# Scaled keys and a softmax in PSUM for the first attention of a two-block model

### What does this kernel compute?

```python
def causal_block_attention(q, k, v):
    ...
    scale = dq ** -0.5
    qb = q.reshape(b, nb, Q_BLOCK, h, dq).transpose(1, 0, 3, 2, 4)
    ...
    def one_block(args):
        q_blk, i = args
        sc = jnp.einsum('bhqd,bhkd->bhqk', q_blk, kt,
                        preferred_element_type=jnp.float32) * scale
        q_idx = i * Q_BLOCK + jnp.arange(Q_BLOCK)
        mask = k_idx[None, :] <= q_idx[:, None]
        p = jax.nn.softmax(jnp.where(mask, sc, -jnp.inf), axis=-1)
        return jnp.einsum('bhqk,bhkd->bhqd', p.astype(vt.dtype), vt)
...
        mod = c_act @ w_ada[l] + b_ada[l]
        sh1, sc1, gt1, sh2, sc2, gt2 = [m[:, None, :] for m in jnp.split(mod, 6, axis=-1)]
        h = x * (1.0 + sc1) + sh1
        ...
        y = jnp.concatenate([a, r], axis=-1) @ w_out[l]
        x = layer_norm(ALPHA * x + gt1 * y, ln1_g[l], ln1_b[l])
```

### What was edited?

The keys are multiplied by -96^-0.5 as ScalarE copies them out of PSUM, so that scores arrive negated and scaled. The mask of the second query tile is subtracted in place in PSUM, on the diagonal keys alone; its minima and exponentials read PSUM, and the exponentials write `Sb`. The transposed probabilities of the first four heads go to banks 4 and 5, those of the last four to 6 and 7, and ScalarE copies both key halves. VectorE takes the first tile's minima before `take(5)`. The product of chunk 9 goes to bank 5 and starts before the last copy to `PT`; `take(9)` stands before the copy to `mixT`.

```diff
--- before.py
+++ after.py
@@ -24,6 +24,7 @@
 QR, KVR, ROPE = 256, 128, 32
 MH, NOPE, MV = 8, 64, 64
 QK = NOPE + ROPE
+KSCALE = -QK ** -0.5
 RH, RDK, RDV = 4, 64, 128
 FF = 4096
 FT = FF // P
@@ -97,7 +98,7 @@
 PROJ_ORDER = (1, 0, 2, 3)
 UQ_BANK = (0, 1, 5, 6)
 KN_BANK = (7, 4)
-ADA_BANK = {4: 1, 5: 2, 6: 3, 7: 2, 8: 3, 9: 0, 10: 5, 11: 6}
+ADA_BANK = {4: 1, 5: 2, 6: 3, 7: 2, 8: 3, 9: 5, 10: 5, 11: 6}
 
 
 def ada_chunk(c):
@@ -2422,7 +2423,7 @@
                 pe.wait_ge(S.sm, part + 1)
                 for k in range(2):
                     for h in range(4 * part, 4 * part + 4):
-                        last = nc.tensor.transpose(psum[:, 4 + 2 * k + part, (h % 4) * P:(h % 4 + 1) * P],
+                        last = nc.tensor.transpose(psum[:, 4 + 2 * part + k, (h % 4) * P:(h % 4 + 1) * P],
                                                    Sb[:, h, k * P:(k + 1) * P], C("ident"))
             last.then_inc(S.p_tr, 1)
             pe.wait_ge(S.mod_ev, 3)
@@ -2440,8 +2441,9 @@
                                                ro[:, t, a * P:(a + 1) * P], C("ident"))
             last.then_inc(S.rg_mm, 1)
 
-            pe.wait_ge(S.p_ev, 3)
+            pe.wait_ge(S.p_ev, 2)
             ada(9)
+            pe.wait_ge(S.sm, 4)
             for h in range(MH):
                 r = slice(64 * (h % 2), 64 * (h % 2) + 64)
                 i = h // 2
@@ -2471,6 +2473,7 @@
                 return last
 
             w_out(0, 0, b_(4)).then_inc(S.yh, 1)
+            pe.wait_ge(S.mod_ev, 6)
             w_out(0, 1, b_(5)).then_inc(S.yh, 1)
             gate_rows(0, 16, 2)
             w_out(1, 0, b_(6)).then_inc(S.used, 1)
@@ -2642,9 +2645,10 @@
                 nc.scalar.copy(vN[:, t, :], b_(t)).then_inc(S.kn_ev, 1)
             for i in range(4):
                 act.wait_ge(S.knope, i + 3)
-                nc.scalar.copy(kT[0:64, 2 * i:2 * i + 2, :], psum[0:64, KN_BANK[i % 2], :]).then_inc(S.kn_ev, 1)
+                nc.scalar.activation(kT[0:64, 2 * i:2 * i + 2, :], psum[0:64, KN_BANK[i % 2], :], ACT.Copy,
+                                     scale=KSCALE).then_inc(S.kn_ev, 1)
             act.wait_ge(S.rot_tr, 1)
-            nc.scalar.copy(kT[64:QK, :, :], psum[64:QK, 0:1, 0:NT].broadcast_to([32, MH, NT]))
+            nc.scalar.activation(kT[64:QK, :, :], psum[64:QK, 0:1, 0:NT].broadcast_to([32, MH, NT]), ACT.Copy, scale=KSCALE)
             nc.scalar.copy(qT[0:QK, 6:8, :], psum[0:QK, 7, :].rearrange("p (a b) -> p a b", a=2))\
                 .then_inc(S.rotT_a, 1)
             act.wait_ge(S.ln_v, 3)
@@ -2657,15 +2661,21 @@
                                             ACT.Identity, bias=gnbias[:, i:i + 1], scale=grs[:, i:i + 1])
             last.then_inc(S.ro_n, 1)
 
-            for i, (buf, first, n) in enumerate(((Sb, 8, 0), (Sb, 8, 4), (S0, 0, 0))):
-                act.wait_ge(S.nm, i + 1)
-                for h in range(n, n + 4 if i < 2 else MH):
-                    last = nc.scalar.activation(buf[:, h, :], buf[:, h, :], ACT.Exp, scale=-1.0,
-                                                bias=nmax[:, first + h:first + h + 1],
-                                                accum_out=rsum[:, first + h:first + h + 1])
+            for part in range(2):
+                act.wait_ge(S.nm, part + 1)
+                for h in range(4 * part, 4 * part + 4):
+                    last = nc.scalar.activation(Sb[:, h, :], psum[:, 4 + h // 2, (h % 2) * NT:(h % 2 + 1) * NT], ACT.Exp,
+                                                scale=-1.0, bias=nmax[:, 8 + h:9 + h], accum_out=rsum[:, 8 + h:9 + h])
                 last.then_inc(S.ex, 1)
+            act.wait_ge(S.nm, 3)
+            for h in range(MH):
+                last = nc.scalar.activation(S0[:, h, :], S0[:, h, :], ACT.Exp, scale=-1.0, bias=nmax[:, h:h + 1],
+                                            accum_out=rsum[:, h:h + 1])
+            last.then_inc(S.ex, 1)
             act.wait_ge(S.p_tr, 1)
-            nc.scalar.copy(PT[:, 1, :, :], psum[:, 4:6, :].rearrange("p a b -> p (a b)")).then_inc(S.p_ev, 1)
+            for k in range(2):
+                nc.scalar.copy(PT[:, 1 + k, :, :].rearrange("p (a h) q -> p a (h q)", a=2), psum[:, 4 + k:8:2, :])\
+                    .then_inc(S.p_ev, 1)
             act.wait_ge(S.rg_mm, 2)
             nc.scalar.copy(mixT[:, 4:8, :], psum[:, 2:4, :].rearrange("p a b -> p (a b)")).then_inc(S.g_ev, 1)
             act.wait_ge(S.pv_mm, 1)
@@ -2866,28 +2876,25 @@
             v.scalar_tensor_tensor(gnbias, gmv[:, :, 0], -1.0, grs, ALU.mult, ALU.mult).then_inc(S.gnb, 1)
             take(4)
 
-            scale = QK ** -0.5
             mask = C("causal").unsqueeze(1).broadcast_to([P, 4, P])
             mask2 = C("causal").unsqueeze(1).broadcast_to([P, 2, P])
             for part in range(2):
-                heads = slice(4 * part, 4 * part + 4)
                 dve.wait_ge(S.sc, part + 1)
-                for a in range(2 * part, 2 * part + 2):
-                    src = b_(4 + a).rearrange("p (h k) -> p h k", k=NT)
-                    v.tensor_scalar(Sb[:, 2 * a:2 * a + 2, 0:P], src[:, :, 0:P], -scale, None, ALU.mult)
-                    last = v.scalar_tensor_tensor(Sb[:, 2 * a:2 * a + 2, P:NT], src[:, :, P:NT], -scale, mask2,
-                                                  ALU.mult, ALU.subtract)
+                both = psum[:, 4 + 2 * part:6 + 2 * part, :].rearrange("p b (h k) -> p (b h) k", k=NT)
+                for a in range(2):
+                    own = both[:, 2 * a:2 * a + 2, P:NT]
+                    last = v.tensor_tensor(own, own, mask2, ALU.subtract)
                 link(last)
-                v.tensor_reduce(nmax[:, 8 + 4 * part:12 + 4 * part], Sb[:, heads, :], AX, ALU.min).then_inc(S.nm, 1)
+                v.tensor_reduce(nmax[:, 8 + 4 * part:12 + 4 * part], both, AX, ALU.min).then_inc(S.nm, 1)
+            dve.wait_ge(S.sc, 3)
+            for a in range(2):
+                last = v.tensor_tensor(S0[:, 4 * a:4 * a + 4, :], b_(a).rearrange("p (h k) -> p h k", k=P), mask,
+                                       ALU.subtract)
+            link(last)
+            v.tensor_reduce(nmax[:, 0:8], S0[:, :, :], AX, ALU.min).then_inc(S.nm, 1)
             take(5)
             dve.wait_ge(S.mod_ev, 2)
             v.tensor_tensor(modc[:, 16:24], modc[:, 16:24], V("b_ada", 16, 24), ALU.add).then_inc(S.mod2, 1)
-            dve.wait_ge(S.sc, 3)
-            for a in range(2):
-                last = v.scalar_tensor_tensor(S0[:, 4 * a:4 * a + 4, :], b_(a).rearrange("p (h k) -> p h k", k=P),
-                                              -scale, mask, ALU.mult, ALU.subtract)
-            link(last)
-            v.tensor_reduce(nmax[:, 0:8], S0[:, :, :], AX, ALU.min).then_inc(S.nm, 1)
 
             def normal(i, buf, heads, cols, w):
                 dve.wait_ge(S.ex, i)
@@ -2899,17 +2906,15 @@
             normal(1, Sb, slice(0, 4), slice(8, 12), NT)
             normal(2, Sb, slice(4, 8), slice(12, 16), NT)
             take(6)
-            dve.wait_ge(S.p_tr, 1)
-            v.tensor_copy(PT[:, 2, :, :], psum[:, 6:8, :].rearrange("p a (b c) -> p (a b) c", c=P)).then_inc(S.p_ev, 1)
             normal(3, S0, slice(0, 8), slice(0, 8), P)
             take(7)
             take(8)
             dve.wait_ge(S.p_tr, 2)
             dve.wait_ge(S.gated, 1)
-            v.tensor_copy(PT[:, 0, :, :], psum[:, 0:2, :].rearrange("p a (b c) -> p (a b) c", c=P)).then_inc(S.p_ev, 1)
+            v.tensor_copy(PT[:, 0, :, :], psum[:, 0:2, :].rearrange("p a (b c) -> p (a b) c", c=P)).then_inc(S.sm, 1)
+            take(9)
             dve.wait_ge(S.pv_mm, 1)
             v.tensor_copy(mixT[:, 2:4, :], b_(7).rearrange("p (a b) -> p a b", a=2)).then_inc(S.mix_ev, 1)
-            take(9)
             dve.wait_ge(S.mod_ev, 6)
             link(v.tensor_tensor(modc[:, 24:40], modc[:, 24:40], V("b_ada", 24, 40), ALU.add))
             link(v.tensor_scalar(modc[:, 32:40], modc[:, 32:40], 1.0, None, ALU.add))
```

### What did one profiled run look like?

The page is one execution under the profiler, slowest core; times in us unless marked ns, Lnnn a source line. Parts: engine busy times, 40 slices in busy tenths (PEclk is TensorE's granted clock), DMA queues, the critical chain, the costliest instruction groups (busy, mean ns, idle before and its releaser), DMA issues.

```text
span 893.4 us, 11955 instructions
## 1 busy us (share of the span) xinstructions
PE 851.8 (95%) x4903; PEld 545.6 (61%) x4903; DVE 365.2 (41%) x847; ACT 178.9 (20%) x365; POOL 87.1 (10%) x85
## 2 busy tenths in 40 slices
PE   6999899999999999999999999999988999999893
PEld 3446767866676774588868888877454334444331
DVE  5735846632233336655174532733255122111004
ACT  3226603100000000322224133431021111011001
POOL 0034241410101110210000000000030000000000
PEclk9999999999999999999999999999999999999898
DMA  9998785733344447022534222222897999999993
GB/s 369 426 422 304 268 346 202 316 154 124 118 169 189 189 188 282 1 94 95 189 102 182 95 95 94 104 95 95 356 390 258 404 361 420 422 421 425 420 413 130
DMA packets 23932, 217.23 MB, mean 243 GB/s; under 512 B 3068, under 2 KB 3348, under 8 KB 9154
## 3 DMA queue, kind: packets, MB, share of 16 engines
q1 hardware_dynamic: 21474, 205.76, 57.9%
q0 software_dynamic: 2400, 10.66, 3.2%
HBM read 215.50 MB, written 2.10 MB: 244 GB/s over the span
## 4 chain that ended last, share of the span: by engine, by line
PE 84%; DVE 5%; DMA 4%; SPq 3%; ACT 1%; issue 1%; DVEq 0%; POOLq 0%; ACTq 0%
PE psum L2497 12%; PE psum L2519 11%; PE psum L523 8%; PE psum L475 6%; PE psum L2278 6%; PE psum L1477 6%; PE psum L806 3%; PE psum L2470 3%; PE psum L2252 3%; PE psum L1532 3%; PE psum L1501 3%; DMA ring<-in_gates 3%; SPq L2120 2%; PE psum L600 2%; PE psum L1447 1%
## 5 line engine op out<-in xcount | busy, mean ns | idle before, releaser
L2497 PE MATMUL psum<-hT,ring 128*128 128x256 f32 x512 | 115.3, 379 | 0.0
L2497 PEld LDWEIGHTS psum<-hT,ring 128*128 128x128 f32 x512 | 97.1, 190 | 24.8 <-issue 13.1
L523 PE MATMUL psum<-hT,ring 128*128 128x272 f32 x320 | 74.2, 393 | 0.0
L1477 PE MATMUL psum<-ring,hT 128*32 128x512 f32 (+1 forms) x176 | 66.2, 610 | 4.1 <-issue 4.1
L1477 PE MATMUL psum<-scr,hT 128*32 128x512 f32 (+1 forms) x240 | 69.9, 629 | 0.1
L523 PEld LDWEIGHTS psum<-hT,ring 128*128 128x128 f32 x320 | 60.6, 190 | 12.9 <-issue 0.5
L2983 DVE TENSOR_TENSOR scr<-ring 128x512 f32<-128x512 f32 x16 | 11.1, 691 | 119.4 <-PE psum L2519 119.4
L2519 PE MATMUL psum<-scr 128*128 128x512 f32 x128 | 59.7, 592 | 0.0
L475 PE MATMUL psum<-hT,ring 128*128 128x256 f32 x256 | 58.6, 383 | 0.0
L2278 PE MATMUL psum<-ring,hT 128*128 128x512 f32 (+1 forms) x128 | 54.3, 588 | 2.1 <-ACT hT L2593 2.1
L475 PEld LDWEIGHTS psum<-hT,ring 128*128 128x128 f32 x256 | 47.5, 190 | 7.0 <-issue 0.6
(11 more groups left out here) (579 smaller groups left out, 1274.8 us busy)
## 6 DMA issues: line engine op xcount, KB each, us to landing
ring<-in_stream SPq DMA_DIRECT2D x54, 2048.0 KB, 9.4
ring<-in_downs SPq DMA_DIRECT2D x16, 1024.0 KB, 20.4
scr<-in_gates SPq DMA_DIRECT2D x7, 2048.0 KB, 29.2
ring<-in_gates SPq DMA_DIRECT2D x6, 2048.0 KB, 21.9
scr<-in_gates SPq DMA_DIRECT2D x9, 1024.0 KB, 11.7
scr<-in_stream SPq DMA_DIRECT2D x4, 2048.0 KB, 17.0
scr<-in_downs SPq DMA_DIRECT2D x6, 1024.0 KB, 12.8
rowB<-in_rows POOLq DMA_DIRECT2D x5, 1024.0 KB, 12.0
```

What stands on the lines that cost most here:

```text
L523: last = mm(psum[:, g % 4, 0:L2], w[:, k, m * P:(m + 1) * P], hT[:, k, :], start=(k == 0), stop=(k == KD - 1))
L1477: last = mm(psum[i * w:(i + 1) * w, 2, :], xg[p % 2][:, k, i * w:(i + 1) * w], block_of(GATE[e], k), start=(k == 0), stop=(k == KD - 1))
L2497: last = mm(psum[:, f if f < 4 else 0, 0:NT], w[:, k, m * P:(m + 1) * P], hT[:, k, META:L2], start=(k == order[0]), stop=(k == order[-1]))
```

### How fast was the old version?

| what | value |
|---|---|
| time, median of 3 runs (lowest to highest) | 897.41 us (895.39 to 897.5) |
| span of the profiled execution | 893.4 us |
| TensorE matmuls busy | 851.8 us, 95% of the span |
| VectorE busy | 365.2 us, 41% |
| ScalarE busy | 178.9 us, 20% |
| share of TensorE in the chain that ended last | 84% |
| TensorE busy within 98.90 to 104.40 us | 5.46 of 5.50 us |
| TensorE busy within 104.40 to 113.50 us | 6.23 of 9.10 us |
| TensorE busy within 113.50 to 118.60 us | 5.03 of 5.10 us |
| TensorE busy within 118.60 to 154.00 us | 35.27 of 35.40 us |

### What happened to the run time?

Run time went down by 0.51%.

The kernel after took 890.81 us (median of 5 runs, 890.36 to 891.71) beside 895.39 us for the kernel before (5 runs, 894.27 to 897.5): ratio 0.9949, 95% interval 0.9927 to 0.9972. Timed again later beside the kernel before it gave 0.9953 (0.9937 to 0.9969).

A forecast was written before the change was run, and what follows sets the result against it. The prediction took TensorE, idle only for VectorE's softmax chain, to set the end: 2.9 us of waits less 0.2 us staying gives 2.7 us, so 897.41 - 2.7 = 894.7 us, range 893.2 to 897.0.

The forecast's parts named there:

- What bounds the stretch: From 98.9 to 118.6 us TensorE sets the end, idle only for VectorE's softmax chain: 1.7, 0.8, 0.2, 0.2 us, together 2.9.
- Scalings off VectorE and chunk 5 gathered later: VectorE's softmax chain: four 418 ns scalings go, 1.3 us; first tile's minimum no longer waits behind chunk 5, about 1.0 us.
- The copy moved to ScalarE: Second tile's transposed probabilities: VectorE's removed copy becomes 1.0 us on a ScalarE that waits there; TensorE's 0.8 us wait goes.
- both 0.2 us waits: TensorE's last two listed waits, 0.2 us each, go because the last copy runs beside the ninth chunk's product.
- PSUM shared by VectorE and ScalarE, the named way to be slower: Simultaneous PSUM use doubles masks and minima, 4.1 us; first normalised part 2.7 us later, about 900 us; slower given 0.07.
- 2.9 - 0.2 = 2.7 us: Size of the gain: TensorE's listed waits, 2.9 us together, less 0.2 us that stays, leave 2.7 us.
- semaphore gaps: Some 0.2 us of TensorE's waits from 98.9 to 118.6 us were to stay.
- The level it was taken from: The time of the kernel before, 897.41 us, from which the forecast subtracted 2.7 us.

### Why was the prediction right in direction and too small?

**The main cause, shown.** TensorE sets the end in the first attention, and there it stood still for VectorE's softmax chain. From its first product of modulation chunk 5 to its first of chunk 9 it needed 14.66 us before and 11.27 us in both traces of the kernel after, with no wait left: 3.39 us. With the masks in PSUM and the new order on VectorE taken out again, it needed 13.05 us: 1.61 us come from the copies on ScalarE together with the earlier chunk 9, and 1.78 us from masks and order on top of them. What follows kept its length within what differs from trace to trace: from the first product of `w_out` to the end it took 774.9 us before, 774.2 and 775.0 us after.

**What bounds the stretch: right.** The forecast named TensorE's waits for VectorE, 1.7, 0.8, 0.2 and 0.2 us, as all there was to win, and all are gone.

**Scalings off VectorE and chunk 5 gathered later: right, and each needs the other.** The forecast gave the scalings 1.3 us and the later gathering about 1.0 us, and put the first tile's minima at 102.1 us and the first normalised part at 104.4 us; they came at 101.7 and 103.75 us. It didn't say that neither part pays alone. With the scalings back on VectorE (and everything else new), the distance from chunk 5 to chunk 9 was 12.57 us and TensorE waited 1.2 us before chunk 7, whose product waits until chunk 5 is gathered. With only the order put back it was 13.04 us: VectorE stood 1.47 us for chunk 5's product, and the 1.7 us wait before the transposes was back. With both put back it was 13.05 us. So, with the copies and chunk 9 new, masks in PSUM without the order are worth 0.01 us, the order without them 0.48 us, both 1.78 us. The order alone, put into the kernel before, shortened the distance by 0.49 us and left the time at 1.0001 of it (0.9978 to 1.0024).

**The copy moved to ScalarE: right, and worth more than was said.** With one of the two copies on VectorE again, the first tile's normalisation waited for it, TensorE stood 0.8 and 0.2 us, and the distance was 12.56 us, 1.29 us more. The forecast put both 0.2 us waits down to the last copy, which now runs beside chunk 9's product. But the one before the retention's transposes came back here, though chunk 9 kept its new place: it hung on VectorE, which gathers chunk 8 behind the copy. Only the wait before chunk 9 can be chunk 9's own, and that wasn't tried alone.

**PSUM shared by VectorE and ScalarE, the named way to be slower: didn't happen.** Minima took 1224 ns from PSUM and 1220 from SBUF, masks 425 ns in place and 416 before. ScalarE's exponentials of 256 elements took 484 ns from PSUM and 498 from SBUF. The two engines did read PSUM at once: the second half's minima ran from 98.0 to 99.2 us and took 1.22 us, as the first half's did before any exponential ran, while ScalarE's exponentials, from other banks, started at 98.06, 98.53 and 98.98 us.

**The step that failed: the size of the gain, "2.9 - 0.2 = 2.7 us".** It measured 3.39 us. First, 0.2 us were to stay as semaphore gaps, for which no row was given, and none stayed: each step was ready before TensorE came to it. Second, the listed waits (2.98 us by the timeline) were taken as the whole price of waiting. A wait can cost more than its idle time, since the matmul behind it no longer overlaps the one ahead of it. The step from the first tile's transposes to the retention's shows it: without a wait the second group starts 0.93 us after the first, though the first takes 1.09 us by the profile, so the two overlap by 0.16 us. With a wait of 0.24 us it started after 1.33 us, so 0.40 us were gained. Over the five steps the gain is 0.41 us above the idle time. Where a matmul ends is modelled by the profile, so the split into idle time and overlap is less sure than the 3.39 us from start to start. The Trainium skill, "TensorE: Matmul & The Clock Gate", section "Step-by-step: what each phase is for", says that a matmul's drain (its last results leaving the array) overlaps the fill of the next and that a lone one can't hide it; the trace agrees, with 3.39 us gained for 2.98 us of idle.

**The level it was taken from.** The forecast subtracted from 897.41 us, the median of three runs. The kernel before later gave medians of 895.39 (5 runs), 895.65 (31) and 894.89 us (13). About 2 us of the 3.9 us by which 894.7 us was too high lie there, more than in the mis-sized gain, which makes 0.7 us. The other 1.2 us are what the first comparison measured (895.39 - 890.81 = 4.58 us) beyond the 3.39 us of the stretch. In the pair of traces, 0.2 us of such a surplus lie ahead of chunk 5 and 0.7 us behind `w_out`'s first product. The second trace of the kernel after lacks those 0.7 us, and the start of chunk 5 differed by 1.4 us between two traces of kernels that are alike up to there. Timed once more, the kernels were 894.89 - 891.03 = 3.86 us apart, and 3.39 us lies in the interval of that comparison (2.8 to 5.6 us) and of the first (2.5 to 6.5 us). I take the remainder for scatter; it wasn't shown to have a cause of its own.

**The range.** Its low end was 893.2 us, 4.2 us below the median of before: it allowed for a gain of 3.39 us, but hardly for the level being lower by 2 us as well.

### What carries over to other kernels?

Where an engine in fixed order alternates between a chain and a product it must wait for, shortening the chain alone may only move its wait to that product; look at what stands next in the order and when its input comes, and change both. Price a wait of TensorE by the distance from start to start of its steps with and without the wait, not by the idle time listed. And take the level from more runs than three before forecasting a change of half a per cent.

### What did the runs show of the hardware?

Some small operations of VectorE took over twenty times as long while GpSimd worked. The timeline after, with VectorE's and GpSimd's lines:

```profile
115.02 4.52 POOL L2165 TENSOR_TENSOR X<-X,rowB 128x2048 f32<-128x2048 f32 x1 [13.32 <-PE psum L2453]
115.59 3.98 DVE L2919 TENSOR_TENSOR modc<-modc,col 128x16 f32<-128x16 f32 x1
...
119.60 0.17 DVE L2920 TENSOR_SCALAR modc<-modc 128x8 f32<-128x8 f32 x1
...
119.62 4.51 POOL L2166 TENSOR_TENSOR X<-X,rowB 128x2048 f32<-128x2048 f32 x1
...
119.81 4.35 DVE L2921 TENSOR_TENSOR small<-modc,col 128x8 f32<-128x8 f32 x1
...
124.19 0.17 DVE L2922 TENSOR_TENSOR small<-modc,col 128x8 f32<-128x8 f32 x1
```

An operation of 8 columns with two SBUF operands took 4.35 us while GpSimd's ran and 0.17 us right after it; both long ones end within 0.05 us of GpSimd's. The Trainium skill, "SBUF — State Buffer", section "SBUF: two separate sides", states an exclusive lock on a port pair that the two engines share, for VectorE operations with two SBUF inputs against GpSimd operations that read SBUF; the trace agrees, with 4.35 against 0.17 us.

There it costs nothing, as TensorE is busy with `w_out`. But the softmax chain of the kernel before paid for it too. The bias of chunk 5 was added while GpSimd worked, in 0.38 us; in the new order the same addition comes after GpSimd's end (99.33 + 2.38 = 101.71 us) and takes 0.17 us. First two lines before, third after:

```profile
99.57 2.38 POOL L2198 TENSOR_TENSOR scr<-scr 128x1024 f32<-128x1024 f32 x1
101.58 0.38 DVE L2884 TENSOR_TENSOR modc<-modc,col 128x8 f32<-128x8 f32 x1
102.23 0.17 DVE L2897 TENSOR_TENSOR modc<-modc,col 128x8 f32<-128x8 f32 x1
```

The long addition again ends with GpSimd's operation (101.96 and 101.95 us). With the old order put back into the kernel after, it took 0.37 us again. So 0.2 us of VectorE's shorter chain came from there; the forecast, which counted about 1.0 us for the gathering in either place, missed them.
